# Turning the K pages on VectorE instead of TensorE in a hybrid decoder step

## The chip, the cores and the metric

One core of a Trainium2 chip runs the whole program. The metric is the device time in microseconds (us), the lower the better. The engines are TensorE (PE; PEld is its weight load), VectorE (DVE), ScalarE (ACT), GpSimd (POOL) and the queue of SyncE (SP), which issues nearly all transfers to 16 DMA engines. SBUF has 128 partitions, and PSUM is where TensorE writes.

## The reference

One step of a decoder with two layers. Layer A is a gated short convolution; from its output come one shared set of keys, values and log forget values. Layer B is an attention with 16 heads of 64 that reads them. 512 prompt tokens attend to themselves; 8 sample sequences of 8 new tokens each attend to 2048 cached positions and to their own new ones. The cache is paged: 16 pages of 128 positions for each sequence, found through a page table.

```python
k_past = cache_k[page_table].reshape(nb, -1, N_HEADS, HEAD_DIM)   # pages (n_pool, 128, 16, 64) f32
v_past = cache_v[page_table].reshape(nb, -1, N_HEADS, HEAD_DIM)
...
s = jnp.einsum('nqhd,nkhd->nhqk', q, k).astype(jnp.float32) * (HEAD_DIM ** -0.5)
s = s + (jnp.transpose(fq, (0, 2, 1))[:, :, :, None]
         - jnp.transpose(fk, (0, 2, 1))[:, :, None, :])
mask = kpos[None, :] <= qpos[:, None]
p = jax.nn.softmax(jnp.where(mask[None, None], s, -jnp.inf), axis=-1)
o = jnp.einsum('nhqk,nkhd->nqhd', p.astype(v.dtype), v)
...
y = x + (o * jax.nn.silu(z)) @ w_out
```

## The kernel before

All data is float32. Projections are made of three products of rounded high and low parts (`piece`, L1224, matrices `w_high`, `w_low`, `xn_high`, `xn_low`). The program runs layer A (to about 300 us), then the query projections of layer B, eight rounds of `query` (to about 372 us), then a loop of eight rounds, `heads(i)`, and at the end the new sample tokens and the output projection.

A round `heads(i)` does two things at once. For the prompt it projects and finishes head pair i: K (`project(0)`), V (`project(1)`) and the gate (`project(2)`), and the attention in four blocks (`block_scores`, `block_turn`, `block_out`). For the sample it does the attention of sequence i, all 16 heads, over its 16 K pages and 16 V pages. Each page is 512 KB, 128 positions on the partitions and 1024 values (16 heads of 64) in each.

K stage of a round: for page k, TensorE turns eight 128x128 blocks of the page (`turn`, L1194) into the PSUM banks T0 and T1. ScalarE copies T0 (L667) and VectorE copies T1 (L1002) into `k_turned` or `k_turned_odd`, two pages to a tile. `unit_scores(u)` (L1382) multiplies unit u, two pages, with the current queries `QC`, four heads at a time on quarters of the array. `QC` comes from `QZ`, where queries are spread with zeros; in it a head pair is contracted over 128 partitions. VectorE adds the suffix sums of the log forget values (`add_suffix`, L1007). `k_turned_odd` lies over `p_turned`, the turned probabilities. The new keys of round i are copied by VectorE into `ks_t` (L1033) for the end of the program. Between the pages TensorE runs pieces of the projections, in a written order.

After the last score unit come the maximum, the exponentials on ScalarE (L708), the turning of the probabilities and of the new K and V rows, and block 0 of the prompt. V stage: for page k, four matmuls (L1497) on quarters of the array, between the prompt's blocks.

Pages come through `page_ring` (`ring`), eight slots, in a stream of 32 per round: pages 0 to 15 are K, 16 to 31 are V. SP issues them in order in its own `heads`, at step n the page n + 8 of the stream, once slot n is free. For a K page that was when TensorE had turned it:

```python
if n < NPG:
    sp.wait_ge(b_t1, 24 * i + n + 1)
else:
    sp.wait_ge(b_used, NPG * i + n - NPG + 1)
load_page(i + (n + RING) // STREAM, (n + RING) % STREAM)
```

`load_page` (L377 to L379) reads the page number from `page_row` into a register of SP (TENSOR_LOAD) and issues one DMA. In between stand the other loads of the round on the same queue: `f_broad` (L409) and three weight tiles (L360), four suffix tiles (L351). The first eight pages of round 0 are issued during the query projections (L385, L396), where also f_new is loaded (L391). POOL scales the weight tiles, copies the next queries into `QC` when the eighth unit is scored (L520), and finishes the new keys (L516). At the end of the program VectorE gates the merged sample output in 16 operations (L1175), before the output tiles that need it.

## Time and profile before

| | |
|---|---|
| median of 3 runs | 977.91 us (976.24 to 978.30) |
| span of the profiled execution, first to last instruction | 973.7 us |
| the profiled execution's own time | not listed beside the runs; the median is 4.2 us above the span |
| TensorE busy | 935.6 us, 96% |
| VectorE, ScalarE, GpSimd busy | 489.1, 384.8 and 168.3 us |
| moved by the DMA engines | 206.40 MB, 212 GB/s over the span |
| TensorE's granted clock, mean | 0.991 of 2.4 GHz |

The span is the time from the first to the last instruction of one execution under the hardware profiler, and the runs are timed from outside without it, hence the small difference. Busy time counts what an engine executes; matmuls are pipelined, so a busy TensorE isn't TensorE at its peak. Idle time of an engine is put down to what released it. The chain that ended last is followed back from the last instruction to what it waited for. The DMA share is the mean busy share of the 16 DMA engines, and can be slightly above 1 in a short window.

### The profile page before, as it was taken

The numbers are of one execution on the slowest core, as the hardware profiler recorded it, in microseconds if no ns is written. First come the engines' busy times: TensorE is split into PE (matmuls) and PEld (weight loads), VectorE is DVE, ScalarE is ACT, GpSimd is POOL, SyncE is SP. The second block draws the span as 40 slices with busy tenths as digits, with TensorE's granted clock in tenths as the row PEclk, the third lists the DMA queues.
The fourth block names the chain that finished last, engine by engine and source line by source line (L and its number), as shares of the span: only waits on it lengthen the run. The fifth ranks groups of instructions, "written<-read, shape, count | busy, mean of one in ns | idle before, by whom it ended". The sixth has DMA issues, their size and how long they took to land.

```text
span 973.7 us, 23729 instructions
## 1 busy us (share of the span) xinstructions
PE 935.6 (96%) x8516; PEld 798.8 (82%) x8516; DVE 489.1 (50%) x1133; ACT 384.8 (40%) x728; POOL 168.3 (17%) x111
## 2 busy tenths in 40 slices
PE   3899999999999999999999999999999999999998
PEld 2899999999998997758768768678687687786898
DVE  5744645555256434453554544644535545545732
ACT  5233333332135443453543544535435445436210
POOL 2243444331130221101102002012020020100000
PEclk8799999999999999999999999999999999999999
DMA  6222222322542525879799799798897997986412
GB/s 211 68 85 86 66 87 84 86 86 89 152 150 81 177 87 178 295 253 368 249 334 335 241 361 317 245 372 297 280 356 251 352 336 241 370 317 227 166 44 98
DMA packets 133188, 206.40 MB, mean 212 GB/s; under 512 B 8831, under 2 KB 91312, under 8 KB 133026
## 3 DMA queue, kind: packets, MB, share of 16 engines
q1 hardware_dynamic: 123538, 199.40, 60.7%
q10 hardware_dynamic: 9088, 4.46, 1.7%
q0 software_dynamic: 528, 2.10, 0.8%
q8 instruction: 20, 0.33, 0.1%
q14 instruction: 14, 0.11, 0.0%
HBM read 195.29 MB, written 10.63 MB: 211 GB/s over the span
## 4 chain that ended last, share of the span: by engine, by line
PE 84%; DMA 5%; DVE 4%; ACT 4%; issue 2%; SPq 0%; ACTq 0%; DVEq 0%
PE psum L1224 41%; PE psum L1194 17%; PE psum L1249 9%; PE psum L1382 7%; PE psum L1497 4%; DMA page_ring<-in_cache_k 4%; ACT sample_scores L708 2%; PE psum L1447 2%; DMA w_raw<-in_a_w_out 1%; PE psum L1425 1%; PE psum L1297 1%; PE psum L1405 1%; PE psum L1427 1%; PE psum L1429 1%; DMA constants<-in_table 0%
## 5 line engine op out<-in xcount | busy, mean ns | idle before, releaser
L1224 PE MATMUL psum<-xn_high,w_high 128*128 128x256 f32 x992 | 233.9, 318 | 2.6 <-DVE xn_low L821 2.6
L1224 PE MATMUL psum<-xn_low,w_high 128*128 128x256 f32 x992 | 213.6, 297 | 0.0
L1224 PE MATMUL psum<-xn_high,w_low 128*128 128x256 f32 x992 | 213.5, 297 | 0.0
L1224 PEld LDWEIGHTS psum<-xn_high,w_high 128*128 128x128 f32 x992 | 162.9, 191 | 19.6 <-issue 16.6
L1224 PEld LDWEIGHTS psum<-xn_high,w_low 128*128 128x128 f32 x992 | 168.1, 190 | 0.0
L1224 PEld LDWEIGHTS psum<-xn_low,w_high 128*128 128x128 f32 x992 | 168.0, 190 | 0.0
L1194 PE MATMUL psum<-constants,page_ring 128*128 128x128 f32 x1024 | 136.4, 276 | 6.3 <-DMA page_ring<-in_cache_k 5.0
L1194 PEld LDWEIGHTS psum<-constants,page_ring 128*128 128x128 f32 x1024 | 114.1, 140 | 33.4 <-issue 31.9
L503 POOL TENSOR_TENSOR w_raw<-w_raw,gains 128x1024 f32<-128x1024 f32 x32 | 60.7, 1897 | 339.2 <-DMA w_raw<-in_b_w_in 218.3
L1002 DVE COPY k_turned_odd<-psum 128x512 f32<-128x512 f32 x64 | 44.1, 690 | 93.1 <-PE psum L1194 93.1
L835 DVE TENSOR_TENSOR w_low<-w_raw,w_high 128x1024 fp32r<-128x1024 f32 x32 | 49.6, 1551 | 78.7 <-ACT w_high L565 78.7
L480 POOL TENSOR_TENSOR w_raw<-w_raw,gains 128x1024 f32<-128x1024 f32 x30 | 63.9, 2131 | 88.4 <-DMA w_raw<-in_a_w_in 88.4
L1002 DVE COPY k_turned<-psum 128x512 f32<-128x512 f32 x64 | 44.1, 689 | 68.3 <-PE psum L1194 68.1
L1497 PE MATMUL psum<-page_ring,p_turned 128*32 128x256 f32 x1024 | 75.4, 388 | 1.1 <-DMA page_ring<-in_cache_v 1.1
L667 ACT ACTIVATE k_turned<-psum 128x512 f32<-128x512 f32 x64 | 38.1, 596 | 93.0 <-PE psum L1194 93.0
L565 ACT ACTIVATE w_high<-w_raw 128x1024 fp32r<-128x1024 f32 x32 | 33.9, 1059 | 93.4 <-PE psum L1224 67.5
L667 ACT ACTIVATE k_turned_odd<-psum 128x512 f32<-128x512 f32 x64 | 38.1, 596 | 71.3 <-PE psum L1194 71.3
L1249 PE MATMUL psum<-w_high,gated_high 128*128 128x256 f32 (+1 forms) x160 | 45.7, 286 | 3.0 <-DVE w_low L855 1.6
L919 DVE TENSOR_TENSOR w_low<-w_raw,w_high 128x1024 fp32r<-128x1024 f32 x30 | 38.0, 1267 | 18.2 <-ACT w_high L616 18.2
L1249 PE MATMUL psum<-w_high_b,gated_high 128*128 128x256 f32 (+1 forms) x160 | 45.3, 283 | 0.1
L1249 PE MATMUL psum<-w_high_b,gated_low 128*128 128x256 f32 (+1 forms) x160 | 45.1, 282 | 0.0
L1249 PE MATMUL psum<-w_low_b,gated_high 128*128 128x256 f32 (+1 forms) x160 | 45.1, 282 | 0.0
(236 smaller groups left out, 1418.7 us busy)
## 6 DMA issues: line engine op xcount, KB each, us to landing
page_ring<-in_cache_k SPq DMA_DIRECT2D x128, 512.0 KB, 5.6
page_ring<-in_cache_v SPq DMA_DIRECT2D x128, 512.0 KB, 4.7
w_raw<-in_a_w_in SPq DMA_DIRECT2D x32, 512.0 KB, 4.0
suffix<-suffix_scratch SPq DMA_DIRECT2D x32, 256.0 KB, 4.6
w_raw<-in_b_w_in SPq DMA_DIRECT2D x16, 512.0 KB, 5.6
w_raw<-in_kv_w SPq DMA_DIRECT2D x16, 512.0 KB, 6.3
w_raw<-in_a_w_out SPq DMA_DIRECT2D x4, 1024.0 KB, 5.0
f_broad<-f_scratch SPq DMA_DIRECT2D x8, 512.0 KB, 6.0
```

The costliest lines, as they stand in the source:

```text
L480: pool.tensor_tensor(WR[:, q % 2, :, :], WR[:, q % 2, :, :], gain(G_A), ALU.mult).then_inc(a_scaled, 1)
L503: pool.tensor_tensor(WR[:, slot, :, :], WR[:, slot, :, :], gain(g), ALU.mult).then_inc(b_scaled, 1)
L565: act.activation(WH[:, slot, :, :], WR[:, slot, :, :], ACT.Copy).then_inc(a_high, 1)
L667: return act.activation(out, src, ACT.Copy)
L835: dve.tensor_tensor(WL[:, slot, :, :], WR[:, slot, :, :], WH[:, slot, :, :].bitcast(F32), ALU.subtract).then_inc(a_split, 1)
L919: dve.tensor_tensor(lo, WR[:, slot, :, :], h.bitcast(F32), ALU.subtract).then_inc(b_split, 1)
L1002: return dve.tensor_copy(out, src)
L1194: return pe.transpose(out, src, CT[0:r, C_ID:C_ID + r])
L1224: mm = pe.matmul(PS[:, bank + h, 0:c.stop - c.start], w[:, k, :], x[:, k, c], start=(k == 0 and n == 0), stop=(k == KT - 1 and n == 2))
L1249: mm = pe.matmul(PS[0:r, bank, 0:SLAB], x[:, k, toks(t)], wp[:, k, :], start=(k == 0 and p == 0), stop=(k == KT - 1 and p == 2))
L1382: mm = pe.matmul(PS[32 * j:32 * j + 32, bank, 0:256], QC[:, 2 * j + pp, :], KTS[u % 2][:, 2 * j + pp, :], start=(pp == 0), stop=(pp == 1), ...
L1497: mm = pe.matmul(PS[32 * j:32 * j + 32, OS, 0:4 * HD], PTS[:, k, 32 * j:32 * j + 32], ring[:, n % RING, 4 * HD * j:4 * HD * (j + 1)], star ...
```

## The change

A K page is no longer loaded with its positions on 128 partitions. Its 16 heads are cut into four groups of four (x = 0 to 3), and its 128 positions into four blocks of 32. Group x goes to partitions 32x to 32x + 31, one partition for each position in a block, with the four blocks of 1 KB behind each other. That takes four DMA instructions for a page, each of 32 partitions with four 1 KB runs, in the order 0, 2, 1, 3. VectorE then turns the page in one instruction, in 32x32 blocks, from the ring into `k_turned` (`turn_page`). A partition of the result is one of 32 dimensions of a group of heads, and half a head is contracted at a time. TensorE's transposes of K pages and the copies out of PSUM are gone. V pages are loaded as before.

What goes with it: the slots' semaphores count 64 for a K page and 16 for a V page (`PAGE_SEM`); SP frees a K slot when VectorE has turned it (`b_kt`); VectorE waits for the V stage of the round before (`b_used`) ahead of page 2, since `k_turned_odd` lies over `p_turned`. The queries are spread by four operations of 32 partitions instead of two of 64; the head order of scores, suffix, f_new and V columns follows (`head_row`). f_new is loaded by four DMAs. New keys go to DRAM (`ks_scratch`, stored at step n = 20 of each round) and come back in the new order by four DMAs in the last round, in place of VectorE's copy. A one-element memset stands before each `add_suffix` in the K stage. The gating at the end takes 32 operations instead of 16. ScalarE's steps of the K stage stand behind each other without the page copies. TensorE's order is otherwise as it was.

```diff
-    kpages = cache_k.rearrange("g p h d -> g p (h d)")
+    kquads = cache_k.rearrange("g (b k) (x h) d -> g x k b (h d)", b=4, x=XQ)
...
         def load_page(b, n):
             page = sp.value_load(PTAB[0:1, bass.ds(b * NPG + n % NPG, 1)], min_val=0, max_val=n_pool - 1)
-            src = (kpages if n < NPG else vpages)[bass.ds(page, 1), :, :]
-            sp.dma_start(ring[:, n % RING, :], src.rearrange("a p n -> (a p) n")).then_inc(b_page[n % RING], 16)
+            if n < NPG:
+                for x in (0, 2, 1, 3):
+                    src = kquads[bass.ds(page, 1), x].rearrange("a k b n -> (a k) b n")
+                    dst = ring[32 * x:32 * x + 32, n % RING, :].rearrange("p (b n) -> p b n", b=4)
+                    sp.dma_start(dst, src).then_inc(b_page[n % RING], 16)
+            else:
+                src = vpages[bass.ds(page, 1), :, :]
+                sp.dma_start(ring[:, n % RING, :], src.rearrange("a p n -> (a p) n")).then_inc(b_page[n % RING], 16)
...
+                if n == 20:
+                    sp.wait_ge(b_normed, i + 1)
+                    sp.dma_start(ks_dram[bass.ds(i * P, P), :], KN_T[:, SEQ:TOK]).then_inc(b_kst, 16)
...
                     if n < NPG:
-                        sp.wait_ge(b_t1, 24 * i + n + 1)
+                        sp.wait_ge(b_kt, NPG * i + n + 1)
...
+            def turn_page(k):
+
+                u = k // 2
+                c = (k % 2) * PAGE
+                dve.wait_ge(b_page[k % RING], page_count(i, k))
+                if k == 2:
+                    dve.wait_ge(b_used, NPG * i)
+                if k % 2 == 0 and u >= 2:
+                    dve.wait_ge((b_c0, b_c1)[u % 2], 8 * i + u // 2)
+                out = KTS[u % 2][:, :, c:c + PAGE].rearrange("p c (b n) -> p b c n", b=4)
+                dve.transpose(out, ring[:, k % RING, :].rearrange("p (b c n) -> p b c n", b=4, c=KT)).then_inc(b_kt, 1)
...
-                turned1(KTS[k // 2 % 2][:, 4:8, c:c + PAGE],
-                        PS[:, T1, :].rearrange("p (k n) -> p k n", k=4)).then_inc(b_t1f, 1)
...
-                dve.tensor_copy(KS[:, bass.ds(i, 1), :].rearrange("p a n -> p (a n)"), KN_T[:, SEQ:TOK]).then_inc(b_kst, 1)
...
-                pe.wait_ge(b_t0f, 24 * i + 2 * u + 2)
-                pe.wait_ge(b_t1f, 24 * i + 2 * u + 2)
+                pe.wait_ge(b_kt, NPG * i + 2 * u + 2)
...
-                pe.wait_ge(b_page[k % RING], (4 * i + k // RING + 1) * 16)
-                page = ring[:, k % RING, :]
-                free0()
-                for p in range(4):
-                    mm = turn(PS[:, T0, p * P:(p + 1) * P], page[:, p * P:(p + 1) * P])
-                mm.then_inc(b_t0, 1)
-                free1()
-                for p in range(4):
-                    mm = turn(PS[:, T1, p * P:(p + 1) * P], page[:, (4 + p) * P:(5 + p) * P])
-                mm.then_inc(b_t1, 1)
```

## Rows read from the trace of the kernel before

**Rows 1.** The page: busy us, share of the span, instructions.

```profile
PE 935.6 (96%) x8516; PEld 798.8 (82%) x8516; DVE 489.1 (50%) x1133; ACT 384.8 (40%) x728; POOL 168.3 (17%) x111
```

**Rows 2.** The page: chain that ended last, by line, share of the span.

```profile
PE psum L1224 41%; PE psum L1194 17%; PE psum L1249 9%; PE psum L1382 7%; PE psum L1497 4%; DMA page_ring<-in_cache_k 4%; ACT sample_scores L708 2%; PE psum L1447 2%; DMA w_raw<-in_a_w_out 1%; PE psum L1425 1%; PE psum L1297 1%; PE psum L1405 1%; PE psum L1427 1%; PE psum L1429 1%; DMA constants<-in_table 0%
```

**Rows 3.** Windows of one round: us, busy time (instructions) of each engine, clock, DMA.

```profile
570.90:608.80 37.90, 37.82 (x363) 31.37 (x363) 15.95 (x35) 14.94 (x26) 7.13 (x4) 1.00 0.98 344
608.80:617.70 8.90, 8.83 (x74) 7.61 (x70) 5.63 (x18) 5.09 (x12) 0.40 (x1) 1.00 0.54 199
617.70:636.90 19.20, 18.55 (x224) 10.64 (x222) 11.60 (x43) 10.37 (x27) 0.61 (x1) 1.00 0.86 294
```

**Rows 4.** Timeline of POOL, rounds 0, 3 and 4: start, duration, instruction, [idle before].

```profile
408.88 0.40 POOL L520 COPY q_current<-q_spread 128x256 f32 x1 [0.26 <-PE psum L1382]
...
609.05 0.40 POOL L520 COPY q_current<-q_spread 128x256 f32 x1 [0.58 <-PE psum L1382]
...
675.11 0.40 POOL L520 COPY q_current<-q_spread 128x256 f32 x1 [0.23 <-PE psum L1382]
```

**Rows 5.** Timeline of the SP queue: start, us from first to last issue, count.

```profile
371.52 9.21 SPq L379 DMA_DIRECT2D page_ring<-in_cache_k  x4
...
631.70 8.99 SPq L379 DMA_DIRECT2D page_ring<-in_cache_k  x8
641.40 0.40 SPq L409 DMA_DIRECT2D f_broad<-f_scratch  x1
...
648.16 0.38 SPq L360 DMA_DIRECT2D w_raw<-in_kv_w  x1
651.51 0.59 SPq L351 DMA_DIRECT2D suffix<-suffix_scratch  x1
```

**Rows 6.** Chain of waits in order of time, at the end of round 3.

```profile
631.70 5.10 DMA page_ring<-in_cache_k
```

**Rows 7.** Groups by line and shape: busy us, mean ns, idle before and releasers.

```profile
L1194 PE MATMUL psum<-constants,page_ring 128*128 128x128 f32 x1024 | 136.4, 276 | 6.3 <-DMA page_ring<-in_cache_k 5.0 <-DVE k_turned L1002 1.2
L1002 DVE COPY k_turned<-psum 128x512 f32<-128x512 f32 x64 | 44.1, 689 | 68.3 <-PE psum L1194 68.1 <-DVE f_query L990 0.2
```

**Rows 8.** Groups by line and shape, two passes of VectorE.

```profile
L919 DVE TENSOR_TENSOR w_low<-w_raw,w_high 128x1024 fp32r<-128x1024 f32 x30 | 38.0, 1267 | 18.2 <-ACT w_high L616 18.2
...
L855 DVE TENSOR_TENSOR w_low_b<-w_raw,w_high_b 128x2048 fp32r<-128x2048 f32 x4 | 9.2, 2289 | 6.5 <-ACT w_high_b L577 6.5
```

**Rows 9.** Timelines of ScalarE's and SP's queues: single DMA instructions.

```profile
617.00 0.47 ACTq L717 DMA_DIRECT2D out_v_prompt<-v_rows  x1
617.57 0.51 ACTq L718 DMA_DIRECT2D out_k_sample<-k_rows  x1
...
7.48 0.55 SPq L313 DMA_DIRECT2D residual<-in_x_sample  x1
```

**Rows 10.** The page's DMA issues: count, KB each, median us from issue to landing.

```profile
page_ring<-in_cache_k SPq DMA_DIRECT2D x128, 512.0 KB, 5.6
...
out_k_prompt<-k_rows ACTq DMA_DIRECT2D x8, 256.0 KB, 2.4
```

**Rows 11.** Timelines of VectorE and TensorE near the end: the gating and its reader.

```profile
927.42 3.75 DVE L1175 TENSOR_TENSOR gated_s<-psum,silu_zs 64x64 f32<-64x64 f32 x16
...
932.62 0.33 PE L1249 MATMUL psum<-w_high,gated_high 128*64 128x256 f32 x1 [1.05 <-DVE gated_low L1178]
```

**Rows 12.** Windows, columns as in rows 3: start of the kernel, and a slab's load.

```profile
8.00:9.00 1.00, 0.00 (x0) 0.00 (x0) 0.86 (x5) 0.72 (x1) 1.00 (x1) 1.00 1.16 407
9.00:10.00 1.00, 0.00 (x0) 0.00 (x0) 1.00 (x1) 0.72 (x3) 0.67 (x1) 1.00 1.06 225
...
236.00:239.00 3.00, 2.97 (x25) 2.77 (x23) 1.66 (x3) 0.69 (x1) 0.00 (x0) 1.00 0.93 317
```

**Rows 13.** Windows near the start of the kernel, columns as in rows 3.

```profile
20.00:25.00 5.00, 1.97 (x8) 1.57 (x8) 4.79 (x9) 2.85 (x5) 1.92 (x2) 0.50 0.00 0
...
30.00:35.00 5.00, 5.00 (x24) 5.00 (x24) 5.00 (x12) 0.00 (x0) 2.37 (x2) 0.54 0.69 199
```

More of the change, by code:

```diff
@@ L54 @@
 SLAB = 256
+XQ = 4
+QH = H // XQ
+PAGE_SEM = (64, 128, 144, 160)
 NSLAB = D // SLAB
@@ L66, in rows, with head_row, page_count @@
     return P if t < QB else NS
+def head_row(h):
+    return XQ * (h % QH) + h // QH
+def page_count(i, n):
+    return PAGE_SEM[-1] * i + PAGE_SEM[n // RING]
 def toks(t):
@@ L110, in build @@
     f_dram = nc.dram_tensor("f_scratch", [H, TOK], F32, kind="Internal").ap()
+    ks_dram = nc.dram_tensor("ks_scratch", [D, NS], F32, kind="Internal").ap()
     h_dram = nc.dram_tensor("h_scratch", [NT * P, D], F32, kind="Internal").ap()
@@ L390, in _ @@
         sp.wait_ge(s_fst, 16)
-        sp.dma_start(CK[:, :], f_dram[:, SEQ:TOK].unsqueeze(1).to_broadcast([H, NQ, NS])).then_inc(s_ck, 16)
+        f_new = f_dram[:, SEQ:TOK].rearrange("(x j) n -> j x n", x=XQ)
+        for j in range(QH):
+            sp.dma_start(CK[32 * j:32 * j + 32, :], f_new[j].unsqueeze(1).to_broadcast([XQ, NQ, NS])).then_inc(s_ck, 16)
         for n in range(4, KT + 2):
@@ L425, in heads @@
                     load_slab(wo_b, 0)
+                if last and n == 22:
+                    sp.wait_ge(b_kst, 16 * NB)
+                    for x in range(XQ):
+                        src = ks_dram[x * SLAB:(x + 1) * SLAB, :].rearrange("(c d) n -> d c n", d=32)
+                        sp.dma_start(KS[32 * x:32 * x + 32, :, :], src).then_inc(s_ksl, 16)
                 if last and n >= STREAM - RING:
@@ new lines, in heads @@
+            pr, sa = both(D0)
+            act.wait_ge(b_proj, KT + 3 * i + 1)
+            act.wait_ge(b_gl, i)
+            act.wait_ge(b_ddve, i + 1)
+            act.activation(prompt2(SQ[:, 0:SEQ]), pr, ACT.Square)
+            act.activation(SQ[:, SEQ:TOK], sa, ACT.Square).then_inc(b_dact, 1)
+            act.wait_ge(b_ss, i + 1)
+            act.wait_ge(b_normed, i)
+            act.activation(RR[:, SEQ:TOK], PS[:, OS, 0:NS], ACT.Ln, bias=EPSB(P), scale=1.0 / HD)
+            act.activation(RR[:, 0:SEQ], PS[:, OP, :], ACT.Ln, bias=EPSB(P), scale=1.0 / HD).then_inc(b_ln, 1)
@@ L965, in query @@
             pr, sa = both(C0 * s)
-            dve.scalar_tensor_tensor(prompt2(QF[:, bass.ds(m, 1), 0:SEQ].rearrange("p a n -> p (a n)")), pr, GQ[:, 0:1],
+            dve.scalar_tensor_tensor(prompt2(QF[:, m, 0:SEQ]), pr, GQ[:, 0:1],
                                      prompt2(RR[:, 0:SEQ]), ALU.mult, ALU.mult)
+            x = 2 * m // QH
             for e in range(2):
-                h = slice(64 * e, 64 * e + 64)
-                c = 16 * s + 8 * e
-                ins = dve.scalar_tensor_tensor(
-                    QZ[h, :, bass.ds(m, 1), c:c + NQ].rearrange("p b a q -> p (b a) q"),
-                    sa[h].rearrange("p (b q) -> p b q", b=NB), GQ[h, 0:1],
-                    RR[h, SEQ:TOK].rearrange("p (b q) -> p b q", b=NB), ALU.mult, ALU.mult)
+                for f in range(2):
+                    h = slice(64 * e + 32 * f, 64 * e + 32 * f + 32)
+                    ins = dve.scalar_tensor_tensor(
+                        QZ[32 * x:32 * x + 32, :, 2 * ((2 * m + e) % QH) + f, NQ * x:NQ * x + NQ],
+                        sa[h].rearrange("p (b q) -> p b q", b=NB), GQ[h, 0:1],
+                        RR[h, SEQ:TOK].rearrange("p (b q) -> p b q", b=NB), ALU.mult, ALU.mult)
             ins.then_inc(q_out, 1)
-        with dve.Fori(0, KT // 2 - 1) as j:
-            for s in range(2):
-                query(2 * j + s, s)
-        query(KT - 2, 0)
+        for m in range(KT - 1):
+            query(m, m % 2)
         dve.wait_ge(s_fn, 1)
@@ L985, in _ @@
         query(KT - 1, 1)
-        dve.wait_ge(s_ck, 16)
+        dve.wait_ge(s_ck, 16 * QH)
         qd = CT[:, C_QD:C_QD + NS]
@@ L1167, in _ @@
             dve.wait_ge(m_ot, b // 2 + 1)
-            for a in range(2):
-                for e in range(2):
-                    pr = slice(64 * e, 64 * e + 64)
-                    src = PS[pr, T0 + b // 2, :].rearrange(
-                        "p (b a j c) -> p a b j c", b=2, a=2, j=4)[:, a, :, :, 8 * (2 * a + e):8 * (2 * a + e) + NQ]
-                    out, gate = (z[pr, :, b * NQ:(b + 2) * NQ].rearrange("p (j a) (b q) -> p a b j q", a=2, b=2)[:, a]
-                                 for z in (GS, SZS))
-                    ins = dve.tensor_tensor(out, src, gate, ALU.mult)
+            for x in range(XQ):
+                a, e = divmod(x, 2)
+                merged = PS[64 * e:64 * e + 64, T0 + b // 2, :].rearrange(
+                    "p (b a j f c) -> p a f b j c", b=2, a=2, j=2, f=2)[:, a, :, :, :, NQ * x:NQ * x + NQ]
+                for f in range(2):
+                    out, gate = (z[64 * f:64 * f + 64, 2 * x:2 * x + 2, b * NQ:(b + 2) * NQ].rearrange(
+                        "p j (b q) -> p b j q", b=2) for z in (GS, SZS))
+                    ins = dve.tensor_tensor(out, merged[:, f], gate, ALU.mult)
         ins.then_inc(m_gs, 1)
```

101 lines of the change are left out of this document (41 added, 60 removed).

## The prediction

> **What bounds the kernel now.** I read the page's engine line and chain first. TensorE is busy 96% of the span [rows 1] and carries most of the chain that ended last: the transposes of L1194 are 17% of the span there, beside projections, scores and value products [rows 2]. A kernel bound like this gets faster by whatever leaves TensorE, as long as nothing else is late. So the question is what the pages' path through the issuing queue, the DMA engines and VectorE looks like once TensorE is quicker.
>
> The windows cut one head (a round of the loop, which I call a head) into three stages [rows 3]: the K stage, 37.9 us, in which 16 K pages are turned and scored; a middle, 8.9 us, softmax and new rows; the V stage, 19.2 us, in which 16 V pages are multiplied. Together 66.06 us, and the same 66.06 us lies between two copies of the next queries, which POOL makes when the last score unit of a head is done [rows 4]. The reader should see that the DMA share is 0.98 in the K stage and 0.54 and 0.86 after it: DMA time per head is 0.98 x 37.9 + 0.54 x 8.9 + 0.86 x 19.2 = 58.4 us of 66.06. DMA is close behind TensorE.
>
> The queue of SP is the view that matters most [rows 5]. Eight K pages in a row are issued in 8.99 us, the last instruction itself 0.33: the pitch is (8.99 - 0.33) / 7 = 1.24 us a page, 0.33 of it the DMA instruction and 0.90 the wait, the load of the page number and the address. SP is then not waiting for anybody; that is its own speed. It starts on the first K page of the next head at 631.70, when the ninth V page has been used and frees its slot, and the chain of waits shows that TensorE starts the next head only as this page lands, 5.10 us later [rows 6]. The prefetch is thus only the eight slots deep, and each head already begins at the pace of SP and DMA.
>
> **What the change removes.** 8 transposes a page, 1024 in all, busy 136.4 us [rows 7], 17 us a head, off TensorE in the K stage. Without them the stage would hold 37.9 - 17 = 21 us of TensorE work. ScalarE's and VectorE's copies out of PSUM (on VectorE 0.69 us for half a page [rows 7]) go too. ScalarE isn't on the chain in that stage, so its share is worth nothing.
>
> **What it adds on VectorE.** One transpose of 128x1024 a page. No row shows this operation. The nearest, a 128x1024 two-operand pass, takes 1.27 us on average; a similar pass of 128x2048, twice the elements, takes 2.29 [rows 8]. I take 1.25 and keep 2.3 as the upper end; below 0.7 it would beat the copy it replaces, which moves half the elements, and I exclude that. VectorE's K stage becomes 16 x 1.25, 7 suffix passes and memsets of about 0.6, the K evacuation 1.0 and one weight pass 1.25: 26.5 us, or 43 at the upper end. The Trainium skill, in "Vector Engine (DVE) Microarchitecture Reference", section "The reshape front-end and per-opcode configuration", says the transposing array sustains an element a cycle per lane; that makes about 1.1 us (estimate from that page), and no row here tests it.
>
> **What it adds on SP.** A K page takes four DMA instructions where it took one, each of 32 partitions by four 1 KB runs. The page number is loaded once. So a K page costs 0.90 + 4d + 3g, d a DMA instruction and g the gap with its address. Rows of d reach from 0.33 (the page) to 0.55 (a 64-partition load); g is 617.57 - 617.00 - 0.47 = 0.10 on ScalarE's queue, without a new offset; with one I allow 0.18 [rows 5, 9]. Low end 0.90 + 1.33 + 0.27 = 2.50 us, high end 0.90 + 2.18 + 0.54 = 3.62. I take d = 0.40, near the k_prompt and f_broad kind, and g = 0.12: 2.86 us, against 1.24 before.
>
> From the issue of a head's first K page to its last score: 16 x 2.86 = 45.8 us of issuing; between them f_broad, two weight tiles and a suffix tile, 0.40 + 0.38 + 0.38 + 0.59 and a gap for each, with the loop's turn 2.9 [rows 5]; landing of the last quarter, between the 2.4 us of a 256 KB store and the 5.6 of a whole page [rows 10], taken as 3.5; turning it 1.25; its scores 1.1. Sum 54.5 us. Before, it was 675.11 - 631.70 = 43.4 us [rows 4, 5]. From the last score to the issue of the next head's first K page nothing changes, 631.70 - 609.05 = 22.65 us: TensorE's order, the exponentials and the first nine V pages set it. New head: 54.5 + 22.65 = 77.2, 11.1 us longer. TensorE's 21 us and VectorE's 26.5 (even 43) lie beside the 54.5 and cost nothing; if SP's cover were gone, VectorE would be next. Head 0 has eight pages loaded during the query phase. Its SP issues the other eight from 371.5 on [rows 5], 8 x 2.86 + 1 + landing, turn and score 5.9 = 401.3, and before the last score was at 408.88 [rows 4]: 7.6 us gained. The seven others lose 7 x 11.1 = 78.
>
> V pages stay one DMA, 1.24. Behind the K pages on SP wait the suffix and weight tiles, each now some 10 to 20 us later, yet used later too. The wait for b_used before page 2 is long fulfilled. The store of the new keys sits at n = 20, where SP waits for V slots anyway; its reload hides under the last V stage. In the query phase the first four K pages and the four loads of f_new hold up the next weight tile by about 7 us, VectorE gets two small operations more per query; TensorE is ahead by about that much, so I take 0 and keep 5 us for the upper end.
>
> **The end of the kernel.** The gating of the sample rows takes 16 operations, 3.75 us together [rows 11]; it becomes 32 of half the partitions, so about 3.7 us more, and TensorE already waits 1.05 us for what follows it [rows 11]. I take 3.6 us, since nothing covers it.
>
> **Sum.** The profiled execution's span is 973.7; the median of the runs is 4.2 above it, which I take as what lies around the span. 973.7 - 7.6 + 78 + 3.6 = 1047.7, and 4.2 around it: about 1050. With the low end of a page's issue (2.50) a head loses 5.3 us and the time is 1011; with the high end (3.62) a head gains 23 us and the time is near 1140.
>
> **The rivals.**
> Narrow transfers bind. In the first microseconds full-height loads move 407 GB/s, and while the 64-partition load is in flight 225 at a like DMA share [rows 12]. If 32 partitions do no better, a K page takes 0.524 MB / 225 = 2.33 us instead of 1.29 at 407; DMA per head goes from 58.4 by 16 x 1.04 to 75.0, and with the 7.7 us it stands still today a head takes 82.7: +117 us in seven, some 1090. Against it: several quarters are in flight at once and may fill both halves. The 1 KB runs alone cost little: loads of such runs (the output weights' slabs) move 317 GB/s at share 0.93, 341 at full, so 1.54 us a page [rows 12]. The Trainium skill speaks against the change here: "SBUF — State Buffer", section "Door 1: The DMA port swizzle", says a transfer of 32 partitions reaches 8 of 16 ports. The Trainium skill adds on the same page, in "Can I just issue two DMAs to hit both halves?", that two such transfers serialize. By that rule the result is this rival's 1090; the row agrees with the half rate for 64 partitions.
>
> The loads are not late (the other side). If a K page's issue cost under 2.17 us, where 16 x 2.17 + 8.7 + 22.65 = 66.06, SP would no longer lengthen a head, and the 17 us would show until DMA binds: 58.4 + 16 x 0.25 = 62.4 us a head, 3.7 less in each of seven, 7.6 less in head 0, 3.6 more at the end: 948. For it: the chain is TensorE's today. Against: four DMA instructions at the shortest row and the 0.90 already make 2.2.
>
> TensorE's clock falls. With 21 us of work in 54, its share is like that of 20 to 25 us, 1.97 of 5, where the granted clock was 0.50; over the 5 us of full work from 30 us on it was still 0.54 [rows 13]. The K stage would hide it; the middle after it would lose up to 5 us a head: 1085.
>
> VectorE's transpose costs four passes, 5 us: 16 of them are 80 us, a head over 110: near 1300.
>
> **How the numbers follow.** SP's issue: 0.52. Narrow transfers: 0.22. Clock: 0.10. Slow transpose: 0.03. Loads not late: 0.08. A pitch near 2.2 with little change: 0.05. The likeliest gives 1050. The range leaves out the faster case, the slow transpose and the tips of d: 1000 to 1110. What a measurement here can tell from no change is about 0.2%, 2 us. Faster 0.08, same 0.03, slower 0.89.
>
> **What would show it.** Right: SP without idle from the first K page of a head to the last, at 2.5 to 3.6 us a page; VectorE waiting for page_ring before most transposes; TensorE waiting for k_turned; heads of 71 to 85 us. Narrow transfers instead: DMA share near 1 through the K stage below 300 GB/s, SP's landing times growing. Wrong: a pitch under 2.2, or heads under 66 us.

## The result and the profile after

The changed kernel takes 1077.32 us (median of 4 runs, 1072.28 to 1088.78) against 978.11 for the kernel before (median of 4). The ratio is 1.099, 95% interval 1.095 to 1.103: ten per cent slower. The longest of the four runs is a slow one and does not count in the ratio. The profiled execution took 1076.36 us, its span 1074.5, so 100.8 us more than the 973.7 before; the medians are 99.2 apart. The forecast was 1050, its range 1000 to 1110.

TensorE's busy share fell as meant, from the 96% of [rows 1]. This is the chain that ended last in the profile after, by engine and by line:

```profile
PE 45%; SPq 25%; issue 12%; DMA 9%; DVE 4%; ACT 3%; POOL 0%; ACTq 0%; DVEq 0%; POOLq 0%
PE psum L1253 25%; SPq L399 17%; PE psum L1278 9%; SPq L394 6%; PE psum L1515 3%; PE psum L1223 3%; DMA page_ring<-in_cache_k 3%; DMA page_ring<-in_cache_v 2%; DMA w_raw<-in_a_w_out 2%; ACT sample_scores L730 2%; PE psum L1410 1%; PE psum L1465 1%; DMA w_raw<-in_a_w_in 1%; DVE k_turned_odd L1043 1%; PE psum L1443 1%
```

Before, the 17% beside the projections were TensorE's transposes [rows 2]. Now SyncE's four DMA instructions of a K page (L399) have 17%, its load of the page number (L394) 6%, and time in which nothing that the profile shows is waited for (issue) 12%. The chain has moved to the queue.

The timeline of SyncE's queue in one round of the changed kernel (start, us from first to last issue, count):

```profile
672.60 21.21 SPq L399 DMA_DIRECT2D page_ring<-in_cache_k  x32
697.02 0.41 SPq L434 DMA_DIRECT2D f_broad<-f_scratch  x1
699.20 0.40 SPq L377 DMA_DIRECT2D w_raw<-in_b_w_in  x1
700.56 10.04 SPq L399 DMA_DIRECT2D page_ring<-in_cache_k  x16
710.86 0.39 SPq L377 DMA_DIRECT2D w_raw<-in_kv_w  x1
711.51 0.65 SPq L368 DMA_DIRECT2D suffix<-suffix_scratch  x1
713.11 10.45 SPq L399 DMA_DIRECT2D page_ring<-in_cache_k  x16
```

Where eight K pages took 8.99 us [rows 5], they now take 21.21. The quarters of a page are issued 0.50 us apart, so that one page follows another after (21.21 - 0.32 - 3 x 0.50) / 7 = 2.77 us on average, against 1.24. Six of the seven steps are 2.71 to 2.74 us long; the seventh holds a pause of 0.36. From the last of these 32 issues at 693.81 to f_broad at 697.02 there are 3.2 us in which nothing is issued. Before it was 0.71 (631.70 + 8.99 to 641.40). The chain of waits shows what lies there (start, us, what):

```profile
693.93 0.06 SPq L472
693.99 2.70 issue
...
697.51 1.52 issue
...
723.25 2.66 DMA page_ring<-in_cache_k
725.91 0.02 issue
725.93 1.26 DVE k_turned_odd L1043
727.19 0.04 issue
727.23 1.93 PE psum L1410 x16
```

L472 is the branch of SyncE's loop. Behind it SyncE stands for 2.70 us and soon after for 1.52, waiting for nothing that the profile shows. The kernel before took 0.29 us for its turn. All six turns of the changed kernel show both stalls, together 4.0 to 4.7 us each time; the eighth round is written out behind the loop and has none. The last rows are the end of the K stage: the last quarter lands 2.66 us after its issue, VectorE turns the page in 1.26, TensorE scores it in 1.93.

The groups by line of the new operation (busy us, mean ns, idle before and what ended it):

```profile
L1043 DVE STREAM_TRANSPOSE k_turned<-page_ring 128x1024 f32<-128x1024 f32 x64 | 78.5, 1238 | 84.5 <-DMA page_ring<-in_cache_k 84.0
...
L1043 DVE STREAM_TRANSPOSE k_turned_odd<-page_ring 128x1024 f32<-128x1024 f32 x64 | 79.4, 1243 | 51.8 <-DMA page_ring<-in_cache_k 51.4
```

VectorE's turn costs 1.24 us and VectorE waits for pages, not the reverse. The windows of the K stage, of the rest of that head, and of two whole heads (columns as in rows 3):

```profile
672.60:729.20 56.60, 37.31 (x298) 24.09 (x297) 29.40 (x50) 7.99 (x15) 6.14 (x3) 0.79 0.77 215
729.20:752.00 22.80, 22.64 (x212) 16.80 (x212) 12.58 (x48) 11.70 (x30) 2.77 (x3) 0.93 1.04 350
591.90:751.50 159.60, 121.22 (x1058) 81.94 (x1056) 86.03 (x205) 42.00 (x99) 18.01 (x13) 0.85 0.85 258
```

Beside [rows 3] the reader sees the K stage at DMA share 0.77 (it was 0.98): the DMA engines stand idle part of the time too. A copy that POOL makes once in each of seven rounds, `q_t`, gives the length of a head (count, min/median/max ns, first and last start), and below it stand the first and the last such copy of the kernel before:

```profile
L557 POOL COPY q_t<-queries x7: 613/613/619, 431.6 to 912.1; 128x512 f32 x7
```

```profile
429.64 0.61 POOL L524 COPY q_t<-queries 128x512 f32 x1 [20.37 <-PE psum L1429]
...
827.89 0.61 POOL L524 COPY q_t<-queries 128x512 f32 x1 [20.19 <-PE psum L1429]
```

(912.1 - 431.6) / 6 = 80.1 us a head, and (827.89 - 429.64) / 6 = 66.4 before. Of the 100.8 us, these six rounds make 82.3; the last head, measured to TensorE's products with the new keys, 11.0; the end of the kernel from there 5.6; the time up to the end of the query phase 5.7; and head 0 gives 3.8 back. The last head has no loop turn in it, and it loses less than the 13.7 us of the others.

### The profile page after: what moved, and what is told of

The parts are those of the page before. It is cut to its first block, busy times and chain, and to the rows that moved or that the text cites. A ratio compares the mean times of both kernels' runs of the same rounds, so it can differ in the third digit from the quotient of the medians.

```text
span 1074.5 us, 22358 instructions
## 1 busy us (share of the span) xinstructions
PE 891.4 (83%) x7492; PEld 727.8 (68%) x7492; DVE 578.4 (54%) x1213; ACT 310.2 (29%) x600; POOL 169.1 (16%) x111
## 4 chain that ended last, share of the span: by engine, by line
PE 45%; SPq 25%; issue 12%; DMA 9%; DVE 4%; ACT 3%; POOL 0%; ACTq 0%; DVEq 0%; POOLq 0%
PE psum L1253 25%; SPq L399 17%; PE psum L1278 9%; SPq L394 6%; PE psum L1515 3%; PE psum L1223 3%; DMA page_ring<-in_cache_k 3%; DMA page_ring<-in_cache_v 2%; DMA w_raw<-in_a_w_out 2%; ACT sample_scores L730 2%; PE psum L1410 1%; PE psum L1465 1%; DMA w_raw<-in_a_w_in 1%; DVE k_turned_odd L1043 1%; PE psum L1443 1%
## 5 line engine op out<-in xcount | busy, mean ns | idle before, releaser
L1253 PEld LDWEIGHTS psum<-xn_high,w_high 128*128 128x128 f32 x992 | 172.8, 200 | 76.4 <-issue 42.5
L1253 PEld LDWEIGHTS psum<-xn_low,w_high 128*128 128x128 f32 x992 | 178.0, 201 | 0.0
L1043 DVE STREAM_TRANSPOSE k_turned<-page_ring 128x1024 f32<-128x1024 f32 x64 | 78.5, 1238 | 84.5 <-DMA page_ring<-in_cache_k 84.0
L1410 PE MATMUL psum<-k_turned,q_current 128*32 128x256 f32 x512 | 47.8, 506 | 90.6 <-DVE k_turned L1043 90.3
L1043 DVE STREAM_TRANSPOSE k_turned_odd<-page_ring 128x1024 f32<-128x1024 f32 x64 | 79.4, 1243 | 51.8 <-DMA page_ring<-in_cache_k 51.4
L1410 PEld LDWEIGHTS psum<-k_turned,q_current 128*32 128x32 f32 x512 | 16.0, 131 | 107.3 <-DVE k_turned L1043 97.6
L1410 PE MATMUL psum<-k_turned_odd,q_current 128*32 128x256 f32 x512 | 44.6, 479 | 22.6 <-DVE k_turned_odd L1043 22.6
L936 DVE TENSOR_TENSOR residual<-psum,residual 128x256 f32<-128x256 f32 (+1 forms) x40 | 16.7, 421 | 58.6 <-PE psum L1278 58.3
L1515 PEld LDWEIGHTS psum<-page_ring,p_turned 128*32 128x32 f32 x1024 | 23.0, 109 | 35.2 <-DMA page_ring<-in_cache_v 16.3
L1278 PE MATMUL psum<-w_high,gated_low 128*128 128x256 f32 (+1 forms) x160 | 46.7, 292 | 0.0
L1278 PE MATMUL psum<-w_low,gated_high 128*128 128x256 f32 (+1 forms) x160 | 46.5, 291 | 0.0
```

The costliest lines, as they stand in the source:

```text
L1043: dve.transpose(out, ring[:, k % RING, :].rearrange("p (b c n) -> p b c n", b=4, c=KT)).then_inc(b_kt, 1)
L1253: mm = pe.matmul(PS[:, bank + h, 0:c.stop - c.start], w[:, k, :], x[:, k, c], start=(k == 0 and n == 0), stop=(k == KT - 1 and n == 2))
L1278: mm = pe.matmul(PS[0:r, bank, 0:SLAB], x[:, k, toks(t)], wp[:, k, :], start=(k == 0 and p == 0), stop=(k == KT - 1 and p == 2))
L1410: mm = pe.matmul(PS[32 * j:32 * j + 32, bank, 0:256], QC[:, 2 * j + f, :], KTS[u % 2][:, 2 * j + f, :], start=(f == 0), stop=(f == 1), til ...
L1515: mm = pe.matmul(PS[32 * j:32 * j + 32, OS, 0:4 * HD].rearrange("p (x d) -> p x d", x=XQ), PTS[:, k, 32 * j:32 * j + 32], ring[:, n % RING ...
```

## The experiments

Theory A says that four transfers a page are the cost: A1 by SyncE's time to issue them, A2 by their narrow form. Theory B says that the cost is in VectorE's turn or the new order of the work, theory C that SyncE's loop turn costs, theory D that TensorE's clock does. A head is measured in each run as above, six rounds between seven copies. Each ratio is to runs of the kernel before that were taken beside it (medians of 977.39 to 979.19 us). k_one_dma and k_four_full leave the K values in another order than the turn wants; their work is the same, and they are there for their times alone. Two sizes in the expectations below are off by a factor: a K page is 128 partitions by 4 KB, and the full-height pieces are 1 KB a partition.

| kernel | us | ratio to before, 95% | us a head | packets of instructions (q14) |
|---|---|---|---|---|
| before | 978.11 | 1 | 66.4 | 14 |
| after | 1077.32 | 1.099 [1.095, 1.103] | 80.1 | 51 |
| k_one_dma | 936.38 | 0.956 [0.950, 0.961] | 61.0 | 13 |
| k_four_full | 1085.03 | 1.109 [1.104, 1.113] | 81.7 | 51 |
| before_four | 1082.28 | 1.107 [1.103, 1.111] | 81.7 | 53 |
| sp_unrolled | 1038.13 | 1.064 [1.058, 1.070] | 74.2 | 32 |
| before_padded | 985.39 | 1.008 [1.005, 1.011] | 67.8 | 45 |
| before_unrolled | 979.56 | 1.000 [0.998, 1.003] | 66.8 | 24 |
| pe_filler | 1076.30 | 1.100 [1.096, 1.105] | 79.3 | 51 |
| two_queues | 1053.63 | 1.077 [1.072, 1.082] | 76.4 | 46 |
| two_unrolled | 1033.16 | 1.059 [1.053, 1.065] | 73.8 | 29 |
| sp_full | 1445.55 | 1.480 [1.473, 1.487] | 126.9 | 32 |
| two_full | 1464.56 | 1.499 [1.491, 1.507] | 127.4 | 29 |
| two_full_both | 1466.52 | 1.499 [1.491, 1.507] | 128.1 | 38 |

### k_one_dma: one transfer a page

```
-                for x in (0, 2, 1, 3):
-                    src = kquads[bass.ds(page, 1), x].rearrange("a k b n -> (a k) b n")
-                    dst = ring[32 * x:32 * x + 32, n % RING, :].rearrange("p (b n) -> p b n", b=4)
-                    sp.dma_start(dst, src).then_inc(b_page[n % RING], 16)
+                src = kpages[bass.ds(page, 1), :, :]
+                sp.dma_start(ring[:, n % RING, :], src.rearrange("a p n -> (a p) n")).then_inc(b_page[n % RING], 64)
```

> The changed kernel with one transfer of 128 partitions by 2 KB for each K page in place of the four of 32 partitions; everything else stays, VectorE's turn in 32x32 blocks too. The positions of a page now lie on the partitions in another order than the turn wants, so the scores are formed from other values of K than the reference's; the work is the same. Theory A (the four transfers are the cost, by SyncE's time for issuing or by their narrow form): the K stage is fed as in the kernel before, a head falls from 80.1 us to 60 to 67, and the time to 940 to 985 us. Theory B (the loss lies in VectorE's turn, in the order of the heads on TensorE or in the later wait of the query phase, and the loads only look late): a head stays above 75 us and the time above 1040.

Measured 936.38 us, 141 less than the changed kernel and 4.4% less than before. Theory B is out: VectorE's turn, the head order and everything else of the change stay in this kernel. The four transfers, with the longer code that they bring, are the whole loss, and they hide a gain of 42 us. Its engine line and two rows of SyncE's timeline:

```profile
PE 843.5 (90%) x7492; PEld 698.9 (75%) x7492; DVE 569.3 (61%) x1213; ACT 311.0 (33%) x600; POOL 172.0 (18%) x111
```

```profile
731.55 10.56 SPq L398 DMA_DIRECT2D page_ring<-in_cache_k  x8
742.82 0.40 SPq L433 DMA_DIRECT2D f_broad<-f_scratch  x1
```

From the last of the eight pages at 742.11 to f_broad there is 0.7 us, as before: no stall. In a whole head the windows show what is next (columns as in rows 3): the DMA share is 1.00 at 335 GB/s, so that transfers, at 61 us a head, bind and not TensorE.

```profile
729.50:790.00 60.50, 52.68 (x520) 36.12 (x514) 42.28 (x99) 20.06 (x48) 8.98 (x6) 0.97 1.00 335
```

### k_four_full and before_four: issue or form

k_four_full keeps four transfers a page and the 1 KB runs, but each covers all partitions. before_four does the same in the kernel before, with TensorE's transposes. The lines of k_four_full inside the loop over x:

```
...
+                    src = kpages[bass.ds(page, 1), :, 256 * x:256 * x + 256].rearrange("a p n -> (a p) n")
+                    sp.dma_start(ring[:, n % RING, 256 * x:256 * x + 256], src).then_inc(b_page[n % RING], 16)
```

> The changed kernel with four transfers for each K page as now, of the same bytes, but each over all 128 partitions with 512 bytes of each, where the change takes 32 partitions with four runs. The K values land in another order than the turn wants, so the scores are formed from other values than the reference's. Theory A1 (SyncE's time for issuing four transfers, 2.70 us a page, sets the K stage): SyncE's pitch is the same and the time stays at 1060 to 1085 us. Theory A2 (a quarter of the partitions is served slower, 67.5 us of transfers a head against 58.4 before): transfers take less of a head and the time falls by 9 us a head or so, to 1005 to 1030. If the shorter runs cost transfers themselves, it could stay where it is with a DMA share as high as now; the windows tell these apart.

> The kernel before, TensorE's transposes of K kept and the output the reference's, with each K page brought by four transfers of 128 partitions by 1 KB in place of one of 128 by 4 KB. Theory A1 (SyncE's issuing of four transfers a page, and its longer loop body, set the pace whatever turns K): the K stage gets SyncE's pitch of 2.7 us a page against the 2.17 of TensorE's transposes, a head goes from 66.4 to 78 to 83 us and the time to 1060 to 1090 us, where the changed kernel is. Rival (TensorE or the turn on VectorE is what costs): under 1000 us.

Both took 81.7 us a head, 1085 and 1082 us. The rows are SyncE's first 32 quarters in k_four_full and its windows of a K stage:

```profile
677.11 21.74 SPq L399 DMA_DIRECT2D page_ring<-in_cache_k  x32
```

```profile
677.10:729.40 52.30, 33.16 (x278) 22.24 (x278) 26.76 (x46) 8.23 (x15) 6.14 (x3) 0.85 0.68 208
```

With full height the DMA share in the K stage is lower (0.68 against 0.77) and the median landing 2.4 us against 2.7, and the time does not fall. Over two heads the transfers' busy time is 0.78 x 82.2 = 64.1 us a head against 0.85 x 79.8 = 67.8: the narrow form costs 3.7 us of DMA time a head, in an engine that is not full. A1 holds, A2 does not, for this kernel. before_four adds the stronger statement: four issues a page, put into the old kernel, bring the whole loss by themselves (1082 us), whatever turns K. Its loop body grows with them, and it shows the stall behind the branch too (2.5 to 3.0 us).

### sp_unrolled, before_padded, before_unrolled: the loop turn

```
-        with sp.Fori(0, NB - 1) as i:
-            heads(i, False)
-        heads(NB - 1, True)
+        for i in range(NB):
+            heads(i, i == NB - 1)
```

> The changed kernel with SyncE's eight rounds written out one after the other, so that SyncE takes no loop branch. In the changed kernel SyncE stood 2.70 and 1.52 us right behind its loop branch, between the eighth and the ninth K page, where the kernel before stood 0.29 us. Theory C (the longer body of SyncE's loop is fetched anew after the branch, and these stalls are on the path): both stalls go, a round gets 3.5 to 4 us shorter and the time falls by 24 to 28 us, to 1049 to 1053. Rival: straight code has to be fetched as well, stalls of the same size stand elsewhere in the round, and the time stays within 5 us of 1077 or gets longer.

It saved 39 us (more than the 24 to 28 expected), 5.9 us a head. The two stalls behind the branch account for 4.2 us of SyncE's time a round in the changed kernel, 25 us over its six turns, which is what was expected. About 1.0 us a head more comes from issuing faster: 32 quarters go out in 20.71 us and not in 21.21, as its timeline says, and the page counts 21990 instructions in place of 22358. The remaining 0.7 us a head was not traced to a cause.

```profile
729.85 20.71 SPq L399 DMA_DIRECT2D page_ring<-in_cache_k  x32
750.66 0.40 SPq L434 DMA_DIRECT2D f_broad<-f_scratch  x1
```

From the last of the 32 issues to f_broad there is 0.1 us now. Stalls of about 0.36 us, which stand here and there in the rounds of both kernels, stayed; behind the query phase no stall without a wait is longer than 0.41 us, so the rival's long stalls elsewhere did not appear.

Is it the length of the body? before_padded adds only waits that are long fulfilled, five ahead of each page load:

```
+                    for p in range(5):
+                        sp.wait_ge((s_cost, s_rows)[p % 2], (32, 16 * 9)[p % 2])
```

> The kernel before with five waits that are long fulfilled ahead of each page load of SyncE's loop, so that the body of its loop grows from 289 to some 430 instructions, as many as in the changed kernel, with no transfer more. Theory C (behind its loop branch SyncE stands because a body of this length has to be fetched anew): a stall of 2 to 3 us stands behind the branch in place of 0.29, with one or two smaller ones behind it, and the trace shows more packets of instructions than 14. Rival (the stall belongs to the many transfers in flight, or to those writes themselves): no stall. The time by theory C: SyncE is ahead of TensorE in the K stage of the kernel before, so that the stall is in part covered; 978 to 1010 us.

Counted between two branches in the trace, a round of SyncE has 283 instructions before, 430 after, and 364 here (fewer than the expectation says: not every added wait has an instruction of its own in the trace). The chain of waits of before_padded:

```profile
717.95 0.05 SPq L441
718.00 5.03 issue
723.07 0.05 issue
723.17 0.05 SPq L409
```

A stall of 5.03 us stands behind the branch of a loop that had 0.29, with no transfer more, and the queue that carries instructions moved 45 packets in place of 14. The trace's own list of packets says when: one of this queue starts at 721.36, inside the stall, and so it is at every one of the six turns. In the changed kernel one starts in each of the two stalls (695.12 and 697.56 in the round above); in the kernel before, none does at any turn. So the stall comes with the longer body and not with the transfers, and instructions are being fetched while it lasts: theory C holds. What the runs don't separate is the length of the body from its place in the program, since every edit that made it longer also moved its ends.

It cost 8 us in all (985.39 against 977.39 beside it), 1.4 a head, and the added waits are in that: SyncE takes 1.44 us a page there and not 1.24. The K stage of the kernel before is held by TensorE, and eight pages are on their way when the stall comes. In the changed kernel SyncE is the path. before_unrolled is the control.

> The kernel before with SyncE's rounds written out. Its loop turn took 0.29 us, so that there is no stall to save: 970 to 982 us. Should written-out rounds cost by themselves (all their instructions are fetched once each), it is the upper end or above.

979.56 us, no change: where the turn is short, there is nothing to save, and written-out rounds of SyncE cost nothing in this kernel.

### pe_filler: TensorE's clock

```
+                if k == 0:
+                    pe.wait_ge(b_t0f, 8 * i)
+                for p in range(8):
+                    turn(PS[:, T0, (p % 4) * P:(p % 4 + 1) * P], CT[:, C_ID:C_ID + P])
```

> The changed kernel with eight discarded 128-column transposes of the identity on TensorE before the scores of each K page, which fill its waits in the K stage; some 0.5 to 0.9 us a page against a pitch of 2.7. Theory D (the granted clock of 0.75 in the K stage, and 0.86 behind it, costs time: scores of the last page 1.93 us where they take 1.07 at full clock, V stage begun at half clock): the granted clock of the K stage rises to 0.9 or more and a head gets 2 to 4 us shorter, 1050 to 1063 us in all. Rival (the clock costs nothing since TensorE waits anyway): 1074 to 1082; if the filler delays the scores behind the last page, up to 1085.

The granted clock of a K stage rose from 0.79 to 0.91 (columns as in rows 3), that of the run from 0.917 to 0.962, and the time stayed within its interval.

```profile
677.70:733.00 55.30, 46.78 (x421) 35.68 (x422) 28.42 (x47) 7.95 (x15) 6.14 (x3) 0.91 0.81 222
```

In the profiled execution, which was the shortest of its four (1072.26 us), a head is 0.8 us shorter; the median, 1076.30 us, shows nothing of it. Theory D's 14 us or more are not there. The filler takes TensorE's time too, so that a cost of a microsecond a head is not excluded.

### two_queues and two_unrolled: half of the issues to ScalarE

```
-                for x in (0, 2, 1, 3):
+                for x in (0, 2):
...
+        def load_half(b, n):
+            page = act.value_load(PTAB[0:1, bass.ds(b * NPG + n % NPG, 1)], min_val=0, max_val=n_pool - 1)
+            for x in (1, 3):
+                src = kquads[bass.ds(page, 1), x].rearrange("a k b n -> (a k) b n")
+                dst = ring[32 * x:32 * x + 32, n % RING, :].rearrange("p (b n) -> p b n", b=4)
+                act.dma_start(dst, src).then_inc(b_page[n % RING], 16)
```

> The changed kernel with the quarters 0 and 2 of each K page issued by SyncE and 1 and 3 by ScalarE, whose busy share is 29%. The output is the reference's. Theory A1 (issuing is the cost): SyncE's pitch falls to some 1.7 us a page and the K stage follows TensorE, VectorE's turn of 1.25 us or the transfers (67.5 us of them a head): a head of 62 to 70 us and a time of 950 to 1010 us. Rival: ScalarE's evictions wait behind its issues, or its page loads wait behind its evictions, and its own longer loop stalls at the branch as SyncE's did; a head of 70 to 80 us and 1010 to 1080 us.

> As the kernel with two issuing engines, and SyncE's eight rounds written out one after the other as well, which alone took 5.9 us from each round of the changed kernel. If SyncE's loop turn is still on the path with half of the quarters moved away (its body is shorter by 64 of 430 instructions or so), a further 2 to 6 us a head, 15 to 40 us in all; if ScalarE or the transfers set the pace, within 5 us of the kernel with two issuing engines and a loop.

two_queues missed theory A1's 950 to 1010 us and came out where its rival said, at 76.4 us a head. two_unrolled took 20 us more off, within its 15 to 40, and is 5 us ahead of sp_unrolled. SyncE's issuing did shrink, and two other limits took its place. The stall at SyncE's turn grew, as the chain of waits of two_queues shows, though the body has now 334 instructions:

```profile
679.33 0.06 SPq L472
679.39 7.22 issue
```

At each of its six turns the stall is 6.9 to 7.6 us long. Written out, that is gone, yet a head still takes 73.8 us. The windows of one head of two_unrolled show why (columns as in rows 3):

```profile
652.60:728.00 75.40, 58.45 (x528) 39.05 (x526) 43.28 (x102) 21.06 (x50) 10.09 (x6) 0.89 1.04 271
```

The DMA engines are full at 271 GB/s, where k_one_dma's were full at 335. A K quarter lands after 7.2 us (SyncE) and 7.4 (ScalarE) by the page's DMA issues, not 2.7. The same bytes keep the engines busy for 1.04 x 73.8 = 77 us a head instead of 68. So transfers bind here, as the rival "narrow transfers bind" of the prediction had it, one bottleneck later. Whether the 32 partitions, the 1 KB runs or the second issuing queue make it, the next three kernels should have told in part.

### sp_full, two_full, two_full_both: the other cut

Each transfer brings 32 positions for all four groups of heads, 128 partitions by 1 KB. SyncE's rounds are written out in all three. From sp_full:

```
+    kparts = cache_k.rearrange("g (b k) (x h) d -> g b x k (h d)", b=4, x=XQ)
...
+                    src = kparts[bass.ds(page, 1), x].rearrange("a x k n -> (a x) k n")
+                    sp.dma_start(ring[:, n % RING, SLAB * x:SLAB * x + SLAB], src).then_inc(b_page[n % RING], 16)
```

> The changed kernel with SyncE's rounds written out and the four transfers of a K page cut the other way: each brings 32 positions for all four quarters of the partitions, 128 partitions by 1 KB. Every value lands where the changed kernel puts it, and the output is the reference's. In the kernel with SyncE's rounds written out and quarters of the partitions the transfers were busy 0.95 of a head, so that their form can count now. If the narrow form costs (67.8 us of transfers a head against 64.1 in the kernel with full-height transfers): a head some 1 to 4 us shorter, 1010 to 1032 us. If SyncE's pitch of 2.6 us a page alone sets the K stage: 1033 to 1043.

> The full-height cut, two of the four transfers issued by SyncE and two by ScalarE, SyncE's rounds written out. With quarters this came to 1033 us at a DMA share of 1.04 and 73.8 us a head. If there the narrow transfers had become the bound: a head falls to 64 to 68 us and the time to 955 to 1000. If ScalarE's place in the order (its issues wait for its evictions), or its loop turn, is the bound: 1015 to 1040.

> As the kernel before this one, and ScalarE's rounds written out as well. If ScalarE's loop turn, now with 32 transfers more in its body, stands on the path as SyncE's did: 2 to 6 us a head, 15 to 45 us less than the kernel before this one. If not, within 5 us of it.

All three missed by 400 us. SyncE's timeline and the windows of a K stage in sp_full:

```profile
723.38 41.47 SPq L398 DMA_DIRECT2D page_ring<-in_cache_k  x32
```

```profile
730.00:765.00 35.00, 13.28 (x87) 8.58 (x85) 8.68 (x13) 0.00 (x0) 0.00 (x0) 0.71 0.27 97
```

The DMA share is 0.27 at 97 GB/s while SyncE issues a transfer every 1.3 us. The share is near 4 of 16, and the trace's list of packets bears this out: in these 35 us never fewer than four and never more than six packets are on their way at once, and exactly four for 24 us, where k_one_dma has some 16 (735 to 760 us). The bytes fit as well: 97 / 0.27 = 359 GB/s for a full share, no less than the 335 of k_one_dma. So the few engines at work are as fast as ever and the others stand idle. With two issuing queues (two_full, 740 to 775 us) it is still four to seven packets for 29 of 35 us: the second queue adds no engines.

Why it is four, the runs don't show. The Trainium skill, "DMA: Bandwidth & Descriptors", section "Why a DMA increments its semaphore by 16 and not by 1", says that a transfer is dealt to the largest number of engines up to 16 that divides the slowest dimension of both sides; this source's slowest dimension is the 4 groups of heads. By that rule it is 4 of 16, 0.25, and the trace agrees with 0.27. No run here split that dimension otherwise, so the cause is argued, not shown.

What these runs were to tell (height or run length in the full state; ScalarE's turn) stays open, because they never reached that state. ScalarE's turn is in fact short in the trace of two_unrolled, at most 0.05 us behind each of its branches with 260 instructions in the body, which makes it an unlikely cost.

## Why the prediction was right, step by step

**The pitch.** The step that decided the sign: a K page costs 0.90 + 4d + 3g on SyncE, and that is above what TensorE or the DMA engines need. Measured d = 0.32, just under the low end, and g = 0.18, the high end; 0.90 + 1.28 + 0.54 = 2.72 against the 2.71 to 2.74 measured and 2.86 predicted. before_four shows the step alone.

**What lies between the pages.** This term was mis-sized. From the first K issue at 672.60 to the last at 723.25 there are 50.65 us; the pages make 15 x 2.72 + 3 x 0.50 = 42.3 of them, and 8.3 lie between, where 2.9 was predicted. Of these 8.3, 4.2 are the two stalls at the loop turn and 0.7 two pauses of 0.36. The turn's 0.29 us was read from the old trace and carried over, though the change made the body longer by half; the longer code was counted in issue time only.

**Luck in the K stage.** From first issue to last score it was 56.6 us, 54.5 predicted, which looks better than it is. The 16 x 2.86 = 45.8 count the first page's 0.90, which lies ahead of its first issue, and the last instruction, which lies in the landing; without these two they are 44.5, against 42.3 measured. So the pages were put 3.5 us too high, which hid most of the 5.4 us that were missing between them. Landing was 2.66 (3.5 predicted), the turn 1.26 (1.25), the scores 1.93 (1.1); these ran at a granted clock of 0.50. From the last score to the next first issue it was 24.4, 22.65 predicted; this was not taken apart. Head: 80.1 on average, 77.2 predicted.

**VectorE's turn.** 1.25 us predicted from the nearest 128x1024 pass, 1.24 measured. The Trainium skill's rule in "Vector Engine (DVE) Microarchitecture Reference", section "The reshape front-end and per-opcode configuration", gave an estimate of 1.1. The trace is 0.14 above that estimate, and with one shape alone no run here shows what makes the rest.

**Head 0, the query phase and the end.** Head 0 gained 3.8 us, not 7.6. Its ninth K page was to go out at 371.5; it went at 380.58, since the query phase ended later and a slot is now free only when VectorE has turned its page. The query phase was taken at 0 with 5 kept; up to its end 5.7 us were lost. These are SyncE's rows there, and above them a store of layer A in the kernel before and in the changed one:

```profile
307.90 0.28 SPq L372 DMA_DIRECT2D out_conv_prompt<-conv_rows  x1
```

```profile
310.40 0.28 SPq L389 DMA_DIRECT2D out_conv_prompt<-conv_rows  x1
...
314.49 10.11 SPq L399 DMA_DIRECT2D page_ring<-in_cache_k  x16
324.64 0.43 SPq L412 DMA_DIRECT2D f_scratch<-f_sum  x1
327.14 2.84 SPq L416 DMA_DIRECT2D f_new<-f_scratch  x4
330.03 0.45 SPq L377 DMA_DIRECT2D w_raw<-in_b_w_in  x1
```

2.5 of the 5.7 us are already there at this store, ahead of the first K page and in code that the change leaves as it was. Among the profiled executions of all the kernels here it stands anywhere from 306.45 to 313.10, so this part is not the change's. From the store to POOL's last copy of the spread queries (372.2 before, 377.8 after) the kernel before takes 64.3 us, before_four 64.3 too, k_one_dma 65.0 and the changed kernel 67.4. So the query phase lost 3.1 us: 2.4 of them go with one transfer a page, and 0.7 stay; of these, VectorE's four spreads of the last query show 0.6 (1.18 us in place of 0.57). The next weight tile goes out at 330.03, 8.1 us later than before (321.96) and 5.6 later as counted from the store, against the 7 of the text, but TensorE was not ahead by that much: it stood 2.15 us at 340.94, by the trace for VectorE's q_spread.

The end cost 5.6 and not 3.6. The 32 gating operations take 0.19 us each, some 6.5 us in all where the 16 took 3.75: 2.7 more, not 3.7. The 128 products with the new keys took 3.03 us, at a granted clock of 0.63, where they took 1.99. The other 1.9 us were not taken apart.

**The sum.** Predicted 74 us, measured 100.8 between the two spans: rounds 93.3 against 78, head 0 short by 3.8, query phase 5.7, end 2.0 more. All misses have one sign. The stalls at the loop turn alone are 25 us over six turns, nearly the whole miss of 27; that the rounds are off by only 15 is the luck named above.

**The rivals.** "Loads not late" gave 62.4 us a head and 948 us, bound by DMA. k_one_dma, where loads are in fact not late, has 61.0 and 936 and is DMA-bound: the other side was worked out rightly, its condition was not met. "Narrow transfers bind" did not hold for this kernel: k_four_full is not faster. By the Trainium skill, "SBUF — State Buffer", section "Door 1: The DMA port swizzle", a transfer of 32 partitions reaches half of the ports, and by its section "Can I just issue two DMAs to hit both halves?" two such transfers serialize; that would halve the rate. In the changed kernel's K stage 215 GB/s at share 0.77 are 279 at full, against 306 for full height (208 at 0.68, k_four_full), 9% less. So no run here shows that halving with four quarters in flight, and the measurement decides. "Clock falls": the clock fell, to 0.79 in the K stage, and by pe_filler the cost of 35 us did not come. "Slow transpose": 1.24 us, not 5.

## What to carry to other kernels

A load that is cut into pieces to suit a cheaper operation must be priced at the issuing queue first: here 16 pages x 4 pieces x 0.5 us, 32 us a head, outweighed 17 us of TensorE work removed. Count the instructions of each loop body that a change makes longer, and look in the trace for idle time right behind the branch: where the queue is the path, writing the rounds out recovered 39 us. When a piece is cut another way, look at the DMA share and the GB/s together: sp_full's 0.27 at 97 GB/s gave the idle engines away, and the slowest dimension of both sides is the first suspect.

## What the hardware showed beyond that

- SyncE's loop turn: 0.29 us with 283 instructions in the body, no stall either with 286 (k_one_dma). With more there is one in every kernel that keeps the loop: 7.2 us with 334 (two_queues), 5.0 with 364 (before_padded), 2.8 with 427 (before_four), 2.7 + 1.5 with 430. Its length does not follow the body's; it goes with the DMA share while it lasts, 1.13, 0.68, 0.35 and 0.46 in the turns looked at. This is read from four kernels and not isolated.
- DMA instructions in a row from SyncE, each with an address of its own, have a pitch of 0.50 us, 0.32 of it the instruction.
- Full DMA engines move 335 GB/s with 4 KB runs from one queue (k_one_dma) and 271 with narrow quarters in 1 KB runs from two (two_unrolled). With a source whose slowest dimension is 4, four engines' worth is busy: 97 GB/s at share 0.27 (sp_full).
- No version here keeps the new layout and beats the kernel before. In this layout a K page has four dimensions on the DRAM side (group of heads, position, block of positions, run), and each kernel here cut it along one of them; 936 us is an estimate of what one transfer a page would bring, from k_one_dma, and no run here has the layout in one.
